# FoX past gates: 64 small loads moved from the GpSimd queue to the SyncE queue, in two halves

## The diff under test

The loop leaves GpSimd's program. SyncE issues the same 64 loads: the gates of requests 0 to 3 behind its first six key pages, ahead of its wait for the end of unit 0, and those of requests 4 to 7 behind the page loads that follow the end of unit 1, ahead of its wait for the end of unit 2. They have a semaphore of their own, and TensorE waits for both.

```diff
-        NPAST = (NPG + 1) * DB * 16
+        NPAST = NPG * DB * 16
...
 # SyncE
                 half(0, range(1, 4))
+
+                def past_gates(b0, b1):
+
+                    with sp.Fori(b0, b1) as b:
+                        for j in range(NPG):
+                            page = sp.value_load(ptab[0:1, bass.ds(b * NPG + j, 1)], min_val=0, max_val=N_POOL - 1)
+                            sp.dma_start(lfp[:, j, bass.ds(b * FH, FH)], I["cache_fox_logf"][bass.ds(l, 1), bass.ds(page, 1)].rearrange("a n p h -> p (a n h)")).then_inc(past_paged, 16)
+
+                past_gates(0, DB // 2)
                 sp.wait_ge(fp_dve, FP_DVE.at(l, "0o"))
...
                 half(1, range(2))
                 half(2, range(1, 2))
+                past_gates(DB // 2, DB)
                 sp.wait_ge(fp_dve, FP_DVE.at(l, "2o"))
...
 # GpSimd
                 decay_row_pair(0)
                 decay_row_pair(1)
-                with pool.Fori(0, DB) as b:
-                    for j in range(NPG):
-                        page = pool.value_load(ptab[0:1, bass.ds(b * NPG + j, 1)], min_val=0, max_val=N_POOL - 1)
-                        pool.dma_start(lfp[:, j, bass.ds(b * FH, FH)], I["cache_fox_logf"][bass.ds(l, 1), bass.ds(page, 1)].rearrange("a n p h -> p (a n h)")).then_inc(past_in, 16)
-
                 pool.wait_ge(*evac_at(l, J_OUT - 2))
...
 # TensorE, in front of the transposes of lfp
                 pe.wait_ge(fp_dve, FP_DVE.at(l, "3o"))
-                pe.wait_ge(past_in, l * NPAST + NPAST)
+                pe.wait_ge(past_paged, l * NPAST + NPAST)
+                pe.wait_ge(past_in, l * (DB * 16) + DB * 16)
...
 # VectorE
-                on((fs_pe, l + 1), (past_in, l * NPAST + NPAST))
+                on((fs_pe, l + 1), (past_in, l * (DB * 16) + DB * 16))
```

More of the change, by code:

```diff
@@ L388, in build @@
         fox_const, fox_out, fox_out2, ko_out = sem("fox_const"), sem("fox_v_out"), sem("fox_v_sample_out"), sem("fox_k_out")
-        decay_out, past_in = sem("decay_rows_out"), sem("past_gates_in")
+        decay_out, past_in, past_paged = sem("decay_rows_out"), sem("last_gates_in"), sem("past_gates_in")
         key_in = [[sem(f"keys_in{i}_{e}") for e in ("sp", "pool")] for i in range(2)]
```

## The computation

```python
for l in range(DEPTH):                       # 2 layers
    yp, ... = layer(yp, pos_p, lp, None, ...)            # prompt: FoX over 1024 tokens, writes k, v, logf out
    k_past  = cache_fox_k[l, page_table].reshape(DB, past_len, FOX_H, HEAD_DIM)
    v_past  = cache_fox_v[l, page_table].reshape(DB, past_len, FOX_H, HEAD_DIM)
    lf_past = cache_fox_logf[l, page_table].reshape(DB, past_len, FOX_H)   # 8 requests x 8 pages
    ys, ... = layer(ys, pos_s, lp, (k_past, v_past, lf_past), ...)

def fox_sample(q, k, v, logf, k_past, v_past, logf_past):
    c_past = jnp.cumsum(logf_past.astype(F32), axis=1)
    ...
    s_past = einsum(q, k_past) * scale + (cn[..., :, None] - cp[..., None, :])
```

## Where the time went without the edit

| what | value |
|---|---|
| time, median of 3 runs | 4204.73 us (lowest 4196.62) |
| the profiled execution, its own time | 4192.24 us |
| its span in the profile | 4190.7 us |
| TensorE busy, matmul | 3923.3 us, 94% |
| VectorE busy | 1362.8 us, 33% |
| ScalarE busy | 640.1 us, 15% |
| GpSimd busy | 317.5 us, 8% |
| TensorE busy from 780 to 830 us, granted clock | 44.02 of 50 us, 1.00 |
| TensorE busy from 830 to 880 us, granted clock | 31.94 of 50 us, 0.76 |
| GpSimd gate loads, 128 in both layers | 4 KB each, 1.9 us from issue to landing |

### Profiler output for the unedited kernel

The page is one execution under the profiler, slowest core; times in us unless marked ns, Lnnn a source line. Parts: engine busy times, 40 slices in busy tenths (PEclk is TensorE's granted clock), DMA queues, the critical chain, the costliest instruction groups (busy, mean ns, idle before and its releaser), DMA issues.

```text
span 4190.7 us, 57285 instructions
## 1 busy us (share of the span) xinstructions
PE 3923.3 (94%) x21558; PEld 2919.2 (70%) x21558; DVE 1362.8 (33%) x2909; ACT 640.1 (15%) x1277; POOL 317.5 (8%) x547
## 2 busy tenths in 40 slices
PE   8899999978989999999998999997889899999998
PEld 5687687745558888866656876875546688887665
DVE  3355224344143333300043542243431433332001
ACT  2222101343000000000022320123420000000000
POOL 1000001411100000000011000023020000000000
PEclk9999999998989999999999999999989899999998
DMA  5300211134411111211123002122181111112121
GB/s 132 26 1 1 57 31 48 44 118 172 162 51 41 40 40 48 62 57 42 36 76 16 1 12 57 31 59 80 61 293 62 41 40 43 47 40 82 39 62 42
DMA packets 277997, 250.58 MB, mean 60 GB/s; under 512 B 24636, under 2 KB 237696, under 8 KB 276496
## 3 DMA queue, kind: packets, MB, share of 16 engines
q1 hardware_dynamic: 244400, 144.89, 13.8%
q0 software_dynamic: 33376, 102.70, 7.3%
HBM read 214.70 MB, written 32.83 MB: 59 GB/s over the span
## 4 chain that ended last, share of the span: by engine, by line
PE 82%; DVE 7%; issue 5%; POOLq 2%; POOL 1%; ACT 1%; DMA 1%; DVEq 0%; another core or an unknown queue 0%; ACTq 0%
PE ps L882 78%; PE ps L886 4%; POOL big L782 1%; POOLq L781 1%; POOLq L782 1%; DVE hT L2373 1%; DVE hT L1726 0%; ACT wd L2739 0%; DMA out_fox_k_prompt<-big 0%; DVE xT L1924 0%; DVE big L1967 0%; DVE big L1962 0%; DVE big L1969 0%; DVE big L1971 0%; DVE wd L1964 0%
## 5 line engine op out<-in xcount | busy, mean ns | idle before, releaser
L882 PE MATMUL ps<-hT,ring 128*128 128x352 f32 (+1 forms) x3712 | 1059.1, 436 | 12.6 <-DVE hT L2373 6.1
L882 PEld LDWEIGHTS ps<-hT,ring 128*128 128x128 f32 x3712 | 703.8, 192 | 312.6 <-issue 18.4
L882 PE MATMUL ps<-big,wd 128*128 128x352 f32 (+3 forms) x2576 | 702.0, 432 | 14.8 <-DVE big L1969 7.2
L882 PEld LDWEIGHTS ps<-big,wd 128*128 128x128 f32 (+2 forms) x2576 | 457.6, 190 | 255.4 <-issue 16.1
L882 PE MATMUL ps<-xT,ring 128*128 128x264 f32 x1408 | 345.4, 389 | 11.7 <-DVE xT L2401 11.7
L882 PEld LDWEIGHTS ps<-xT,ring 128*128 128x128 f32 x1408 | 269.9, 192 | 58.7 <-DVE xT L2401 12.6
L882 PE MATMUL ps<-hT,wd 128*128 128x264 f32 (+1 forms) x1184 | 274.8, 410 | 0.0
L882 PEld LDWEIGHTS ps<-ring,hT 128*128 128x128 f32 (+1 forms) x2304 | 239.7, 183 | 13.8 <-issue 12.7
L882 PE MATMUL ps<-ring,hT 128*128 128x128 f32 (+1 forms) x2304 | 242.0, 275 | 2.6 <-ACT xT L2618 2.6
L882 PEld LDWEIGHTS ps<-hT,wd 128*128 128x128 f32 (+1 forms) x1184 | 204.7, 183 | 38.3 <-DVE hT L2309 2.8
L2442 DVE TENSOR_TENSOR xT<-ps,xT 128x1056 f32<-128x1056 f32 x16 | 20.1, 1258 | 598.6 <-PE ps L882 598.6
(11 more groups left out here) (390 smaller groups left out, 3674.5 us busy)
## 6 DMA issues: line engine op xcount, KB each, us to landing
ring<-in_w_in SPq DMA_DIRECT2D x60, 512.0 KB, 3.8
ring<-in_w_gate SPq DMA_DIRECT2D x44, 512.0 KB, 4.6
ring<-in_w_up SPq DMA_DIRECT2D x44, 512.0 KB, 4.0
wd<-in_w_down SPq DMA_DIRECT2D x16, 1408.0 KB, 7.1
x_kept<-xT POOLq DMA_DIRECT2D x32, 528.0 KB, 3.9
xT<-x_kept POOLq DMA_DIRECT2D x32, 528.0 KB, 9.9
big<-in_cache_fox_k SPq DMA_DIRECT2D x48, 256.0 KB, 4.8
big<-in_cache_fox_k POOLq DMA_DIRECT2D x48, 256.0 KB, 6.0
```

What stands on the lines that cost most here:

```text
L882: return pe.matmul(out, lhsT, rhs, start=start, stop=stop, skip_group_check=True)
```

## Expected

The prediction took GpSimd's order of work, not arithmetic, to bound the start of unit 1. Removing 18.9 us a layer, 38 us in two layers, with a little for scatter between runs, gave 4165 us, range 4148 to 4190.

## Measured

Faster: a run takes 0.69% less time than it did.

The changed kernel takes 4171.45 us (median of five, 4168.34 to 4176.3), the kernel before 4196.62 us (median of five, with two more runs than the prediction saw). The ratio is 0.9931, 95% interval 0.992 to 0.9942, that is 24 to 34 us less; the forecast was 38 us less. One execution of the kernel before took 5398.4 us and is left out of the ratio. The span of the profiled execution fell from 4190.7 to 4166.8 us, by 23.9 us.

A forecast was written before the change was run, and what follows sets the result against it.

The forecast's parts named there:

- The mechanism: At unit 1's start, GpSimd's 64 gate loads, 91 us, delay the store of unit 0's keys; ScalarE idles 16.87 us.
- The move to SyncE: Each half of the gate loads costs SyncE about 41 us beside its page loads; nothing should reach the path.
- The route to a slower kernel: 32-byte rows go slowly through SyncE's queue: at 4 us a load, two layers end near 4277 us; chance 0.03.
- the price of the stall: Unit 1's period, 59.35 us against unit 2's 40.49: late release costs 18.9 us a layer, 38 us in two layers.

## Afterwards

### Why the prediction was right, and what its sum got wrong

FoX over the prompt runs in four units, 0 to 3. Each starts with TensorE's transposes of the unit's keys, which ScalarE then copies to a tile; GpSimd stores the tile and releases it for the next unit.

**The mechanism: right, and the main cause of the outcome.** The prediction said that GpSimd's 64 gate loads, 91 us, stood ahead of the store of unit 0's keys and so held up ScalarE's copy of unit 1's keys for 16.87 us in each layer. After the change the copy comes at 836.62 instead of 851.34 us. With the loop left where it was and the first key store alone given to SyncE, the kernel took 4173.19 us against 4201.39 before, the whole gain (the changed kernel: 4171.45 against 4196.62); with all loads kept on GpSimd but behind the releases, 4175.91. So the gain is the early release of one tile, and neither a faster queue nor less work on GpSimd.

**The move to SyncE: right.** The prediction gave each half 41 us and room to spare. They took 42.52 and 43.37 us, the second ended 32 us ahead of the page loads behind unit 3, and with all 64 loads ahead of the end of unit 0 the kernel took 4175.83 us, no less. The route to a slower kernel, loads of 4 us on SyncE, rested on no row and did not appear: they took 1.37 us.

**The size: the term that was mis-sized is the price of the stall.** The prediction took 59.35 us for the stalled unit 1, less 40.49 us for unit 2 behind it, 18.86 us a layer, and doubled that to 38. The time fell by 24 to 34 us (25.2 between the medians) and the span of the profiled execution by 23.9. From one start of key transposes to the next, in us:

| | before | after | forecast |
|---|---|---|---|
| unit 1, first layer | 59.35 | 43.17 | 40.49 |
| unit 2, first layer | 40.49 | 41.77 | 40.49 |
| unit 1, second layer | 57.35 | 41.84 | 40.49 |
| unit 2, second layer | 40.48 | 42.97 | 40.48 |

What made up the price shows in rows of the kernel before: ScalarE's copies of the keys of unit 1 (stalled) and unit 2 in the first layer and of unit 1 in the second, then two stretches of 10 us behind the stalled copies, whose granted clock is the third figure from the end.

```profile
851.34 1.01 ACT L2746 COPY big<-ps 128x1024 f32<-128x1024 f32 x1 [16.87 <-POOLq L817]
895.00 1.01 ACT L2746 COPY big<-ps 128x1024 f32<-128x1024 f32 x1 [1.19 <-PE ps L886]
2914.85 1.01 ACT L2746 COPY big<-ps 128x1024 f32<-128x1024 f32 x1 [16.73 <-POOLq L817]
```

```profile
851.00:861.00 10.00, 8.08 (x32) 4.32 (x34) 2.59 (x7) 5.62 (x16) 3.07 (x5) 0.50 0.54 157
2915.00:2925.00 10.00, 8.29 (x54) 4.50 (x55) 3.29 (x10) 5.47 (x16) 3.07 (x5) 0.76 0.56 157
```

- The late release itself was 31.2 us. The stalled copy came 16.82 and 16.68 us behind the start of unit 1's key transposes in the two layers, against 1.13 us in unit 2: 15.69 and 15.55 us late. After the change it comes 2.01 us behind that start in both layers, 29.5 us earlier together.
- The other 6.5 of the 37.7 us were not the release. From the copy to the next key transposes unit 1 took 42.53 and 40.67 us, unit 2 39.36: 3.17 and 1.31 us more, at a granted clock of 0.50 and 0.76 over the first 10 us. And the stalled unit of the second layer took 57.35 us, where the prediction doubled the first layer's 59.35: 2.0 us that were never there.
- The lower clock did not go away with the stall. Unit 1 without its stall still takes 2.68 and 1.35 us more than 40.49, and unit 2, which had been at full clock before, 1.28 and 2.49 us more: 7.8 us together. Eight key transposes that take 1.04 to 1.10 us at full clock took 1.26 to 1.97 us, with a granted clock of 0.85 to 0.93 over the first 20 us of a unit. Eight more matmuls in the wait at each unit's end held the clock at 1.00, the transposes at 1.04 us and units 1 and 2 of both layers at 41.15 us, 0.66 of it the price of the matmuls themselves.
- Up to the start of unit 3, that makes 37.7 - 2.0 - 7.8 = 27.9 us, which is the sum of the table's differences. From there to the first product behind the sample requests' attention the changed kernel loses another 4.0 us in the first layer and 1.6 in the second, and 1.7 us come back in other stages, which leaves the 23.9. Unit 3 has 1.36 and 1.28 us of this loss, again at a lower clock (0.93 over its first 20 us in the first layer). Another 1.6 us lie in one row of the first layer, 32 page transposes ahead of the second group of sample requests; before and after:

```profile
1036.73 4.81 PE L886 MATMUL ps<-ident,big 128*128 128x128 f32 x32
...
1023.17 6.42 PE L891 MATMUL ps<-ident,big 128*128 128x128 f32 x32
```

The granted clock over this row was 0.76 before and 0.56 after. With the extra matmuls, and so with unit 3 at full clock, the row took 6.43 us again; why the clock is lower there is open.

The price of a stall was thus read from a neighbour that ran under better conditions than the stalled unit would have without its stall. In the kernel before units 2 and 3 of both layers happened to start at full clock; in the changed kernel units 1 to 3 of both layers all lost time to the lower one.

That the forecast time, 4165 us, lies only 6 us from the measured 4171.45 is in part luck. The saving was 13 us too large against the medians, and the time it was taken from, 4204.73 us, the median of the first three runs, lay 8 us above the later median of five.

### What to carry to other kernels

When an engine that does little (GpSimd was busy 8% of the time) holds back a busy one, look for what stands behind its loops in its program: here one store and one release were worth the whole 0.6 to 0.7%, and moving that store alone, or putting the loop behind it, did as well as moving 64 loads to another engine. Price a stall by how much earlier the held instruction can start, here 15.69 and 15.55 us, and not by the difference to a neighbour's period: the 31.2 us that this gives lie inside the measured 24 to 34, the 37.7 do not. Read it in every layer, and allow for the clock: put a few us a unit into the range where TensorE has short waits at the unit's border.

### What was not expected of the hardware

TensorE's clock fell at the start of a unit in some executions of the same work and not in others. At the end of a unit the last product, two rows deep, takes 1.98 us for its four records, then TensorE waits 1.10 us for ScalarE, before the change and after it. In the kernel before, five of the six starts of units 1 to 3 in the two layers had key transposes of 1.09 to 1.10 us, and unit 1 of the first layer 1.97 us; in the changed kernel the same six took 1.26 to 1.97 us. The fall can also come a little behind the start. In the kernel where SyncE stores unit 0's keys, units 1 and 2 took 40.50 us once, in the second layer, and otherwise 41.64 to 41.83 us; one of these, unit 1 of the first layer, had transposes of 1.09 us and then a granted clock of 0.57 from 840 to 844 us.

What decides whether the clock falls is open. That it falls at such a border or within 2 us behind it, the rows show; with the extra matmuls, 2.05 us of them in the wait, it stayed up in six starts of six of one execution. The page "TensorE: Matmul & The Clock Gate" of the Trainium skill says in Part 1, on the clock gate, that the clock is set by how busy the engine has lately been, at one of two levels. The trace agrees as far as the extra matmuls go, with 0.85 to 0.93 without them and 1.00 with them. Why units 2 and 3 of the kernel before kept 1.00 with the same 1.10 us of waiting, no run here shows.
